# Scan products on GpSimd and one four-wide tile for the convolution's sample state in a decoder step

## Chip, cores and metric

One Trainium2 chip, one core of it. The metric is the device time of one execution in microseconds (us); the time before is the median of three runs.

## The reference

One inference step of two layers in float32, for 512 prompt positions and 8 sample tokens (T = 520 columns together). Layer 0 is a Mamba-2 mixer (SSD), layer 1 differential attention; each has a squared-ReLU MLP behind it. What the change touches is the depthwise convolution of the sample tokens and the chunked scan of the prompt:

```python
xpad = jnp.concatenate([buf, xbc], axis=1)        # buf: the last 3 raw rows
acc = b + sum(xpad[:, k:k + length] * w[k] for k in range(4))
conv_state = xpad[:, -3:]                          # an output
...
xg = x * dt[..., None]                             # 4 chunks of 128 positions
a_cum = jnp.cumsum(a * dt, axis=-1)
decay = jnp.exp(jnp.where(causal, a_cum[..., :, None] - a_cum[..., None, :], -jnp.inf))
y_diag = jnp.einsum('bcgls,bcgrls,bcsgrp->bclgrp', cb, decay, xg)
decay_end = jnp.exp(a_cum[..., -1:] - a_cum)
states = jnp.einsum('bcsgn,bcgrs,bcsgrp->bcgrpn', bc, decay_end, xg)
```

There are 32 heads in 4 groups of 8. The final state of the scan (`pssm`), the last three raw rows of the prompt (`pconv`) and those of each sample token (`sconv`) are outputs too.

## The kernel before

It is written by hand: each engine has its own list of instructions, and semaphores order them across engines. Weights stream from memory in 216 blocks of 512 KB through a ring of five (`raw`, `RAW` = 5). ScalarE makes the high half of a block (`highs`, L812), VectorE the low half (`split`, L1109), and TensorE does three products per pair of halves. A tile is one block's worth of output rows, 48 matmuls of 260 columns.

The order of stages: load and normalise x; 24 tiles of the x/B/C projection, each convolved on VectorE (with a small dt product between the fourth and the fifth tile); the chunked scan; the z projection beside the sample tokens' state update; then the out-projection, MLP, attention, MLP. During the scan no weight block is used.

**The scan** goes over four groups `g`, eight heads `k` each, in pairs `n`. Per group:
- TensorE turns x (`x_turn`) chunk by chunk, and VectorE multiplies it by dt into `xdt` (`x_dt(g, c)`, four chunks, one operand in PSUM); chunks 0 and 1 are made at the end of the group before. `x_decayed` multiplies `xdt` by the decay to the chunk's end into `xde` (both in SBUF), which feeds the four state matmuls (L551).
- `masked_adt(k)` makes `uH` and `uL` (uadtH, uadtL: the triangle times head k's a*dt, high and low part, 128x512), two buffers. It waits until the head two before has been summed. TensorE's `seg_sum(k)` (L524 to L534) sums them into PSUM, ScalarE takes the exponential (`decay`, L874), `decayed_cb(k)` multiplies it by the masked C*B product `cbm` (both in SBUF), and TensorE forms the diagonal part from it (L564).
- VectorE carries the state over the chunks in `hst`: one copy from PSUM (L1263), three products with the chunk decay (SBUF only, L1266), three additions (one operand in PSUM). TensorE forms the off-diagonal part from it (L570), and `ssd_out(n)` puts both into yT by three instructions, the last of which (L1239) reads SBUF only.

VectorE's order in a group: `masked_cb`, `masked_adt` of head 0, `x_dt` 2 and 3, `masked_adt` of head 1, `x_decayed`, then each `decayed_cb(k)` followed by `masked_adt(k + 2)`, with the state's steps and `ssd_out` between them. VectorE waits for `fin_out`, the landing of the group before's `pssm`, ahead of its first write to `hst`.

**The sample state.** `cin` (three old rows per token) is loaded by one transfer, ScalarE writes the new raw column into `xnew` (L844), and VectorE's `sample_conv` reads both. In the first group of the scan VectorE copies the last two of `cin` and `xnew` into `cout` (L1278, L1279), which is sent out as `sconv`.

**SyncE** issues every transfer, on one queue, in the order of its list: constants, x, the first five blocks, `cin`, the page table, then the blocks from the sixth on, each when its place in the ring is free. After the projection come `pconv`, `pssm` of each group, and `sconv` behind the first of them. GpSimd has 74 instructions in the whole kernel, among them products of the normalisations (L392, L397, L403) and of the attention's pages (L412, L415); it does nothing in the scan.

Of the kernel before, what the change touches and what calls it, by code (L numbers as in the profile page):

```python
# [10 lines left out]
ALU = mybir.AluOpType  # L11
# [49 lines left out]
def build(nc, wblk, wdt, x_t, pvec, consts, rope, ssm_in, conv_in, kcache, vcache, ptab,  # L61
# [63 lines left out]
    zq = at("zq", [P, 2, T], q0 + 32960)  # L125
    rg = at("rg", [P, NG, T], O_F)
    s0 = O_HID + 49152
    cin = at("cin", [P, NCONV, NB, 3], s0)
    xnew = at("xnew", [P, NCONV, NB], s0 + 2304)
    xsm = at("xsm", [P, NCONV, NB, 4], s0 + 3072)  # L130
    cout = at("cout", [P, NCONV, NB, 3], s0 + 3072)
    xsc = at("xsc", [P, NCONV, NB], s0 + 6144)
    pcv = at("pcv", [P, NCONV, 3], s0 + 6912)
    slr = at("slr", [P, P], s0 + 7200, F32R)
# [101 lines left out]
    osq_s, on_mm, on_rd, or_s, ox_s, ohi, olo, cf_s, p1_s = (sem(n) for n in (  # L236
        "o_sq", "o_mm", "o_sum_read", "o_r", "o_normed", "o_hi", "o_lo", "coefs_ready", "map1_scaled"))
    pw_s = sem("page_products")
    cs_s = sem("convstate_ready")
    st_out, fin_out, kv_out, y_out = sem("conv_rows_out"), sem("final_state_out"), sem("kv_out"), sem("y_out")  # L240
    hs_out = [sem("hs_out0"), sem("hs_out1")]
    block = ctx.enter_context(nc.Block())
# [54 lines left out]
    def _(sp):  # L297
# [7 lines left out]
        sp.dma_start(wdr[:, :, :], wdt).then_inc(in_par, 16)  # L305
        for s in range(2, RAW):
            sp.dma_start(raw[:, s, :], wblk[s, :, :]).then_inc(raw_in[s], 16)
        sp.dma_start(cin[:, :, :, :], conv_in).then_inc(cs_in, 16)
        sp.dma_start(ptile[:, :], ptab).then_inc(pt_in, 16)

        def stream(a, b):
# [6 lines left out]

        sp.wait_ge(cv, NCONV)
        sp.dma_start(pconv, pcv[:, :, :]).then_inc(st_out, 16)  # L320
        for g in range(NG):
            sp.wait_ge(h_s, NCH * (g + 1))
            sp.dma_start(pssm[:, g, :], hst[:, NCH - 1, :]).then_inc(fin_out, 16)
            if g == 0:
                sp.wait_ge(cs_s, 1)
                sp.dma_start(sconv, cout[:, :, :, :]).then_inc(st_out, 16)

        sp.wait_ge(y_s, NPAIR)
        sp.wait_ge(fin_out, 16 * NG)
# [56 lines left out]
    @block.gpsimd  # L386
    def _(pool):
        def scale_output(p):

            pool.wait_ge(rp_s, p + 1)  # L390
            for m in range(KT):
                pool.tensor_tensor(fT[:, m, :], fT[:, m, :], rpost[:, :], ALU.mult).then_inc(fr_s, 1)  # L392

        pool.wait_ge(r0, 1)
        pool.wait_ge(hg_s, KT)
        for t in range(1, KT, 2):
            pool.tensor_tensor(sq8[:, t, :], fT[:, t, :], rpre[:, :], ALU.mult).then_inc(ax[1], 1)  # L397


        for q in range(NPAIR):  # L400
            if q % 3:
                pool.wait_ge(g_r, q // 4 + 1)
                pool.tensor_tensor(yT[:, q, :], yT[:, q, :], rg[:, q // 4, :], ALU.mult).then_inc(g_n[1], 1)  # L403
        for p in range(3):
            scale_output(p)
            if p == 1:
                pool.wait_ge(sa_s, 1)
                for b in range(NB):
                    one, two = vtile[:, 2 * b % 4, :, :], vtile[:, (2 * b + 1) % 4, :, :]
                    for pg, x in enumerate((one, two)):  # L410
                        pool.wait_ge(vp_in[(2 * b + pg) % 4], 16 * (b // 2 + 1))
                        pool.tensor_tensor(x, x, satt[:, pg, :].rearrange("p (h b) -> p h b", h=AH)[:, :, b:b + 1]  # L412
                                           .broadcast_to([P, AH, P]), ALU.mult).then_inc(pw_s, 1)
                    pool.wait_ge(pw_s, 2 * b + 2)
                    pool.tensor_tensor(one, one, two, ALU.add).then_inc(pv_s, 1)  # L415
        scale_output(3)
# [377 lines left out]
    def _(sc):  # L794
# [42 lines left out]
        for m in range(NCONV):  # L837
            sc.wait_ge(blk, m + 1)
            if m >= 2:
                sc.wait_ge(cv, m - 1)  # L840
            g = 2 * (m % 2)
            A(xr[:, m % 2, 3:3 + HALF], G[g][:, 0:HALF], ACT.Copy).then_inc(xr_in, 1)
            A(xr[:, m % 2, 3 + HALF:3 + SEQ], G[g + 1][:, 0:SEQ - HALF], ACT.Copy).then_inc(xr_in, 1)
            A(xnew[:, m, :], G[g + 1][:, SEQ - HALF:HALF], ACT.Copy).then_inc(taken, 1)  # L844
            highs(m + 1 + HIS)
            if m:
                silu_tile(m - 1)
            if m == 6:

                sc.wait_ge(dt_u, 1)  # L850
                sc.preload_act_table_set(LN_EXP)
                own(A(dtl[:, :], dtu[:, :], ACT.Abs))
                own(A(dtl[:, :], dtl[:, :], ACT.Exp, scale=-1.0))
                A(dtl[:, :], dtl[:, :], ACT.Ln, bias=misc[0:32, 9:10]).then_inc(dt_l, 1)
            elif m == 12:
                sc.wait_ge(dtx_mm, 1)
                A(dtx[:, :, :].rearrange("p q b -> p (q b)"), W[1][:, 0:P], ACT.Copy).then_inc(dtx_s, 1)
            elif m == 16:
                sc.wait_ge(dex_mm, 1)
                sc.wait_ge(sda_s, 1)  # L860
                A(dex[:, 0:2, :].rearrange("p q b -> p (q b)"), W[3][:, 0:2 * P], ACT.Exp)
                A(dex[:, 2, :], dex[:, 2, :], ACT.Exp).then_inc(dex_s, 1)
# [236 lines left out]
    def _(v):  # L1099
# [54 lines left out]
        def sample_conv(a, b):  # L1154

            v.wait_ge(taken, b)
            for k in range(4):
                own(TT(xsm[:, a:b, :, k], cin[:, a:b, :, k] if k < 3 else xnew[:, a:b, :],
                       pc("conv_w", 24 * k + a, b - a).unsqueeze(2).broadcast_to([P, b - a, NB]), ALU.mult))
            own(v.tensor_reduce(xsc[:, a:b, :], xsm[:, a:b, :, :], AXX, ALU.add))  # L1160
            TT(xsc[:, a:b, :], xsc[:, a:b, :], pc("conv_b", a, b - a).unsqueeze(2).broadcast_to([P, b - a, NB]),
               ALU.add).then_inc(scv, 1)
# [53 lines left out]
                own(ins) if k < 3 else ins.then_inc(cv, 1)  # L1216
            split(m + 1 + HIS)
        v.wait_ge(dex_s, 1)
        def masked_adt(k):
            if k >= 2:  # L1220
                v.wait_ge(sg_mm, k - 1)
            for dst, src in ((uH, adH), (uL, adL)):
                TT(dst[:, k % 2, :].rearrange("p (c l) -> p c l", c=NCH),  # L1223
                   cst[:, C_UP:C_UP + 1, :].broadcast_to([P, NCH, P]),
                   src[:, :].bitcast(F32).rearrange("p (c h) -> p c h", c=NCH)[:, :, k:k + 1]
                   .broadcast_to([P, NCH, P]), ALU.mult).then_inc(ua_s, 1)

        def x_decayed(g):
            for c in range(NCH):
                v.wait_ge(xd_s, g * NCH + c + 1)  # L1230
                TT(r8(xde[:, c, :]), r8(xdt[:, c, :]), hb(deb, c, g), ALU.mult).then_inc(xe_s, 1)

        def ssd_out(n):

            v.wait_ge(eb_s, n + 1)
# [5 lines left out]
        for g in range(NG):  # L1241
            if g:
                masked_cb(g)
            masked_adt(8 * g)
            x_dt(g, 2)
            x_dt(g, 3)
            masked_adt(8 * g + 1)
            x_decayed(g)

            def decayed_cb(k):  # L1250
                v.wait_ge(sg_s, k + 1)
                TT(dec[:, k % 4, :], dec[:, k % 4, :], cbm[:, :, :].rearrange("p c l -> p (c l)"), ALU.mult
                   ).then_inc(md_s, 1)
                if k % 8 < 6:
                    masked_adt(k + 2)

            decayed_cb(8 * g)
            if g:
# [15 lines left out]
                ssd_out(n - 1)  # L1274
            if g == 0:
                sample_conv(17, NCONV)
                v.wait_ge(scv, 3)
                own(v.tensor_copy(cout[:, :, :, 0:2], cin[:, :, :, 1:3]))  # L1278
                v.tensor_copy(cout[:, :, :, 2], xnew[:, :, :]).then_inc(cs_s, 1)  # L1279
            if g + 1 < NG:  # L1280
                x_dt(g + 1, 0)
                x_dt(g + 1, 1)
# [394 lines left out]
```

## Time and profile before

| | |
|---|---|
| Median of 3 runs | 1738.83 us (1738.35 to 1739.07) |
| Profiled execution, its own time | 1738.35 us |
| its span in the profile | 1736.6 us |
| TensorE (PE) busy | 1552.7 us, 89% of the span |
| VectorE (DVE) busy | 1028.8 us, 59% |
| ScalarE (ACT) busy | 655.3 us, 38% |
| GpSimd (POOL) busy | 127.0 us, 7% |
| Mean granted TensorE clock | 0.943 of full speed |

Busy times are of the whole span; which engine sets the pace differs from stage to stage. Matmul rows are pipelined, so their durations overlap. A row in order of time gives the start and the duration in us, the engine, line, operation, output<-inputs and the count of merged instructions, and in brackets how long the engine had been idle and what ended that.

### The profile page before, as it was taken

How to read it: one execution, taken by the hardware profiler on the slowest of the kernel's cores; microseconds unless marked ns; L12 is line 12 of the kernel's file. 1: busy time of each engine (PE TensorE's matmuls, PEld its weight loads, DVE VectorE, ACT ScalarE, POOL GpSimd, SP SyncE). 2: the span in 40 equal slices, each digit the busy share in tenths (PEclk: the TensorE clock that was granted, in tenths of full speed). 3: DMA queues.
4: the chain of work that ended last, by engine and by line, in shares of the span. 5: the costliest groups of instructions: out<-in, count | busy, mean ns of one | idle time of the engine just before them, and what ended most of it. 6: DMA issues, size and time to landing. Idle time of an engine off the chain costs nothing.

```text
span 1736.6 us, 28516 instructions
## 1 busy us (share of the span) xinstructions
PE 1552.7 (89%) x11978; PEld 1461.3 (84%) x11978; DVE 1028.8 (59%) x1421; ACT 655.3 (38%) x1301; POOL 127.0 (7%) x74
## 2 busy tenths in 40 slices
PE   6999788997896999999996999966686999999995
PEld 6999556996796999999995999833376999999994
DVE  6677999899625543244346447988945543234444
ACT  4434222798424432133224322345544432123220
POOL 1000000001202000000002000043402000000002
PEclk8999999998897999999997999968888999999997
DMA  4222000465121222222221232523111222222221
GB/s 157 86 85 86 27 7 13 156 226 202 56 91 49 98 86 98 86 97 90 94 96 51 94 126 97 198 94 117 55 37 61 85 86 98 88 96 93 91 85 50
DMA packets 44195, 160.08 MB, mean 92 GB/s; under 512 B 5026, under 2 KB 5410, under 8 KB 43810
## 3 DMA queue, kind: packets, MB, share of 16 engines
q1 hardware_dynamic: 44066, 158.25, 26.6%
q8 instruction: 95, 1.56, 0.4%
q14 instruction: 34, 0.28, 0.1%
HBM read 142.07 MB, written 16.16 MB: 91 GB/s over the span
## 4 chain that ended last, share of the span: by engine, by line
PE 49%; issue 25%; DVE 21%; ACT 2%; DMA 2%; POOL 1%; SPq 0%; POOLq 0%; DVEq 0%; ACTq 0%
PE GP L422 14%; PE GP L424 14%; PE GP L423 14%; DVE hT L1344 2%; DVE wL L1109 1%; PE GP L564 1%; DVE misc L1492 1%; DVE kq L1445 1%; DVE hs L1297 1%; POOL fT L392 1%; DVE hc L1300 1%; DVE yss L1301 1%; DVE misc L1503 1%; PE GP L570 1%; DVE uadtH L1223 1%
## 5 line engine op out<-in xcount | busy, mean ns | idle before, releaser
L422 PE MATMUL GP<-aH,wH 128*128 128x260 f32 x1920 | 553.4, 288 | 46.7 <-DVE aL L1339 35.1
L424 PE MATMUL GP<-aH,wL 128*128 128x260 f32 x1920 | 549.1, 286 | 0.0
L423 PE MATMUL GP<-aL,wH 128*128 128x260 f32 x1920 | 547.6, 285 | 0.0
L422 PE MATMUL GP<-hidH,wH 128*128 128x260 f32 x1536 | 439.4, 286 | 4.3 <-DVE hidL L1312 4.3
L424 PE MATMUL GP<-hidH,wL 128*128 128x260 f32 x1536 | 435.2, 283 | 0.0
L423 PE MATMUL GP<-hidL,wH 128*128 128x260 f32 x1536 | 434.0, 283 | 0.0
L422 PEld LDWEIGHTS GP<-aH,wH 128*128 128x128 f32 x1920 | 368.1, 192 | 51.8 <-issue 38.0
L1109 DVE TENSOR_TENSOR wL<-wraw,wH 128x1024 fp32r<-128x1024 f32 x216 | 265.1, 1228 | 195.5 <-ACT wH L812 195.0
L423 PEld LDWEIGHTS GP<-aL,wH 128*128 128x128 f32 x1920 | 368.4, 192 | 0.1
L424 PEld LDWEIGHTS GP<-aH,wL 128*128 128x128 f32 x1920 | 368.2, 192 | 0.0
L812 ACT ACTIVATE wH<-wraw 128x1024 fp32r<-128x1024 f32 x216 | 229.0, 1060 | 291.3 <-PE GP L424 290.5
L422 PEld LDWEIGHTS GP<-hidH,wH 128*128 128x128 f32 x1536 | 290.6, 189 | 6.1 <-issue 3.8
L423 PEld LDWEIGHTS GP<-hidL,wH 128*128 128x128 f32 x1536 | 290.4, 189 | 0.3
L424 PEld LDWEIGHTS GP<-hidH,wL 128*128 128x128 f32 x1536 | 290.3, 189 | 0.0
L1380 DVE TENSOR_TENSOR rsq<-rel 128x520 f32<-128x520 f32 x64 | 44.8, 700 | 178.5 <-ACT rel L992 178.5
L392 POOL TENSOR_TENSOR fT<-fT,rpost 128x520 f32<-128x520 f32 x32 | 50.9, 1623 | 925.6 <-ACT rpost L802 925.6
L991 ACT ACTIVATE rel<-GP 128x260 f32<-128x260 f32 x64 | 24.8, 388 | 229.4 <-PE GP L424 229.4
L1215 DVE SCALAR_TENSOR_TENSOR cacc<-xr,pv,cacc 128x512 f32<-128x512 f32 x72 | 54.1, 752 | 2.6
L1046 ACT ACTIVATE probs<-GP,misc 128x128 f32<-128x128 f32 (+3 forms) x64 | 33.1, 521 | 56.5 <-DVE misc L1493 56.5
L1328 DVE TENSOR_TENSOR acc<-acc,sqt 128x520 f32<-128x520 f32 x28 | 19.6, 700 | 58.2 <-ACT sqt L962 57.7
L1344 DVE SCALAR_TENSOR_TENSOR hT<-fT,pv,hT 128x520 f32<-128x520 f32 x32 | 42.6, 1356 | 14.6 <-POOL fT L392 14.6
L412 POOL TENSOR_TENSOR vtile<-vtile,satt 128x1024 f32<-128x1024 f32 x16 | 32.4, 2032 | 257.2 <-ACT snb L1081 197.2
(255 smaller groups left out, 1670.6 us busy)
## 6 DMA issues: line engine op xcount, KB each, us to landing
wraw<-wblk SPq DMA_DIRECT2D x216, 512.0 KB, 3.3
hs<-ssm_in SPq DMA_DIRECT2D x16, 512.0 KB, 3.7
sssm<-hs SPq DMA_DIRECT2D x16, 512.0 KB, 3.3
ktile<-kcache SPq DMA_DIRECT2D x16, 512.0 KB, 3.6
vtile<-vcache SPq DMA_DIRECT2D x16, 512.0 KB, 4.4
hT<-x_t SPq DMA_DIRECT2D x4, 520.0 KB, 6.3
kt_out<-kT SPq DMA_DIRECT2D x1, 2080.0 KB, 11.0
vt_out<-vT SPq DMA_DIRECT2D x1, 2080.0 KB, 10.0
```

The lines of the kernel that those rows point to most:

```text
L392: pool.tensor_tensor(fT[:, m, :], fT[:, m, :], rpost[:, :], ALU.mult).then_inc(fr_s, 1)
L412: pool.tensor_tensor(x, x, satt[:, pg, :].rearrange("p (h b) -> p h b", h=AH)[:, :, b:b + 1] .broadcast_to([P, AH, P]), ALU.mult).then_inc ...
L422: pe.matmul(out, lh, rh, start=first, stop=False)
L423: pe.matmul(out, lh, rl, start=False, stop=False)
L424: return pe.matmul(out, ll, rh, start=False, stop=last)
L812: A(wH[:, j % HIS, :], raw[:, j % RAW, :], ACT.Copy).then_inc(w_hi, 1)
L991: A(rel[:, m % 2, HV[0]], G[gb][:, 0:HALF], ACT.Relu)
L1046: A(pr[:, n % 4, j, 0:w], G[2 * (n % 2) + j][:, 0:w], ACT.Exp, scale=QK_SCALE, bias=misc[:, 20 + 2 * (n % 2) + j:21 + 2 * (n % 2) + j], ac ...
L1109: TT(wL[:, j % RAW, :], raw[:, j % RAW, :], wH[:, j % HIS, :].bitcast(F32), ALU.subtract).then_inc(w_lo, 1)
L1215: ins = STT(a, xr[:, m % 2, k:k + SEQ], pc("conv_w", 24 * k + m), a, ALU.mult, ALU.add)
L1344: STT(hT[:, m, :], fT[:, m, :], pc(gpost, m), hT[:, m, :], ALU.mult, ALU.add).then_inc(h_n, 1)
L1380: TT(rsq[:, m % 2, :], rel[:, m % 2, :], rel[:, m % 2, :], ALU.mult).then_inc(u_sq, 1)
```

## The change

`masked_adt` and `x_decayed` move from VectorE's list into GpSimd's: 64 and 16 instructions. GpSimd does per group the masked products of heads 0 and 1, then the four `xde` products, then heads 2 to 7. `cin`, `xnew` and `cout` give way to one tile `xs4` of four values per token: the transfer in writes values 0 to 2, ScalarE writes value 3, and the transfer out reads values 1 to 3. The two copies into `cout` and their semaphore go. `sconv` is now issued ahead of the first `pssm`, behind `pconv`, once the last tile has been taken from PSUM.

```diff
-    cin = at("cin", [P, NCONV, NB, 3], s0)
-    xnew = at("xnew", [P, NCONV, NB], s0 + 2304)
+    xs4 = at("xs4", [P, NCONV, NB, 4], s0)
     xsm = at("xsm", [P, NCONV, NB, 4], s0 + 3072)
-    cout = at("cout", [P, NCONV, NB, 3], s0 + 3072)
@@ sync
-        sp.dma_start(cin[:, :, :, :], conv_in).then_inc(cs_in, 16)
+        sp.dma_start(xs4[:, :, :, 0:3], conv_in).then_inc(cs_in, 16)
...
         sp.dma_start(pconv, pcv[:, :, :]).then_inc(st_out, 16)
+        sp.wait_ge(taken, NCONV)
+        sp.dma_start(sconv, xs4[:, :, :, 1:4]).then_inc(st_out, 16)
         for g in range(NG):
             sp.wait_ge(h_s, NCH * (g + 1))
             sp.dma_start(pssm[:, g, :], hst[:, NCH - 1, :]).then_inc(fin_out, 16)
-            if g == 0:
-                sp.wait_ge(cs_s, 1)
-                sp.dma_start(sconv, cout[:, :, :, :]).then_inc(st_out, 16)
@@ gpsimd
+        def masked_adt(k):
+            if k >= 2:
+                pool.wait_ge(sg_mm, k - 1)
+            for dst, src in ((uH, adH), (uL, adL)):
+                pool.tensor_tensor(dst[:, k % 2, :].rearrange("p (c l) -> p c l", c=NCH),
+                                   cst[:, C_UP:C_UP + 1, :].broadcast_to([P, NCH, P]),
+                                   src[:, :].bitcast(F32).rearrange("p (c h) -> p c h", c=NCH)[:, :, k:k + 1]
+                                   .broadcast_to([P, NCH, P]), ALU.mult).then_inc(ua_s, 1)
+
+        pool.wait_ge(in_par, 32)
+        pool.wait_ge(adt_s, 1)
+        pool.wait_ge(dex_s, 1)
+        for g in range(NG):
+            masked_adt(8 * g)
+            masked_adt(8 * g + 1)
+            for c in range(NCH):
+                pool.wait_ge(xd_s, g * NCH + c + 1)
+                pool.tensor_tensor(r8(xde[:, c, :]), r8(xdt[:, c, :]), hb(deb, c, g), ALU.mult).then_inc(xe_s, 1)
+            for k in range(8 * g + 2, 8 * g + 8):
+                masked_adt(k)
@@ scalar
-            A(xnew[:, m, :], G[g + 1][:, SEQ - HALF:HALF], ACT.Copy).then_inc(taken, 1)
+            A(xs4[:, m, :, 3], G[g + 1][:, SEQ - HALF:HALF], ACT.Copy).then_inc(taken, 1)
@@ vector
-                own(TT(xsm[:, a:b, :, k], cin[:, a:b, :, k] if k < 3 else xnew[:, a:b, :],
+                own(TT(xsm[:, a:b, :, k], xs4[:, a:b, :, k],
...
-        def masked_adt(k):
...
-        def x_decayed(g):
...
-            masked_adt(8 * g)
             x_dt(g, 2)
             x_dt(g, 3)
-            masked_adt(8 * g + 1)
-            x_decayed(g)
...
-                if k % 8 < 6:
-                    masked_adt(k + 2)
...
-                v.wait_ge(scv, 3)
-                own(v.tensor_copy(cout[:, :, :, 0:2], cin[:, :, :, 1:3]))
-                v.tensor_copy(cout[:, :, :, 2], xnew[:, :, :]).then_inc(cs_s, 1)
```

## Rows read from the trace of the kernel before

**Rows 1.** The page's VectorE line: busy tenths in 40 equal slices of the span.
```profile
DVE  6677999899625543244346447988945543234444
```

**Rows 2.** Busy by stretch: PE, PEld, DVE, ACT, POOL, granted clock, DMA share, GB/s.
```profile
212.00:243.00 31.00, 24.12 (x122) 16.69 (x122) 30.12 (x51) 6.84 (x12) 0.00 (x0) 0.94 0.05 18
243.00:274.00 31.00, 25.35 (x139) 18.10 (x137) 29.70 (x50) 6.35 (x11) 0.00 (x0) 0.94 0.03 10
```

**Rows 3.** VectorE in order of time, 211 to 252 us.
```profile
211.36 0.37 DVE L1278 COPY cout<-cin 128x384 f32<-128x384 f32 x1
...
216.91 1.28 DVE L1168 TENSOR_TENSOR xdt<-WP,dtt 128x512 f32<-128x512 f32 x2
...
223.52 0.68 DVE L1263 COPY hst<-GP 128x512 f32<-128x512 f32 x1
...
238.35 0.68 DVE L1223 TENSOR_TENSOR uadtL<-cst,adtL 128x512 fp32r<-128x512 f32 x1
...
250.40 1.28 DVE L1168 TENSOR_TENSOR xdt<-WP,dtt 128x512 f32<-128x512 f32 x2
```

**Rows 4.** TensorE in order of time, same stretch.
```profile
217.74 0.77 PE L524 MATMUL WP<-uadtH,slr 128*128 128x512 f32 x1 [3.80 <-DVE xdt L1168]
...
230.51 0.94 PE L570 MATMUL GP<-bcT,hst 128*128 128x128 f32 x6 [1.61 <-DVE hst L1267]
```

**Rows 5.** One group of VectorE instructions by line and form.
```profile
L1223 DVE TENSOR_TENSOR uadtH<-cst,adtH 128x512 fp32r<-128x512 f32 x32 | 21.8, 682 | 0.1
```

**Rows 6.** GpSimd lines: min/median/max duration in ns, first and last start.
```profile
L412 POOL TENSOR_TENSOR vtile<-vtile,satt x16: 1908/1912/2482, 1143.8 to 1251.5; 128x1024 f32<-128x1024 f32 x16
...
L392 POOL TENSOR_TENSOR fT<-fT,rpost x32: 1277/1732/1753, 543.4 to 1731.0; 128x520 f32<-128x520 f32 x32
```

**Rows 7.** GpSimd, then VectorE, in order of time after 543 us.
```profile
543.36 12.74 POOL L392 TENSOR_TENSOR fT<-fT,rpost 128x520 f32<-128x520 f32 x8 [96.78 <-ACT rpost L802]
...
544.67 3.46 DVE L1344 SCALAR_TENSOR_TENSOR hT<-fT,pv,hT 128x520 f32<-128x520 f32 x2 [2.52 <-POOL fT L392]
```

**Rows 8.** GpSimd, then VectorE, in order of time after 1149 us.
```profile
1149.96 4.09 POOL L412 TENSOR_TENSOR vtile<-vtile,satt 128x1024 f32<-128x1024 f32 x2
1154.13 2.34 POOL L415 TENSOR_TENSOR vtile<-vtile 128x1024 f32<-128x1024 f32 x1
...
1152.41 0.42 DVE L1491 TENSOR_TENSOR GP<-GP,cst 128x256 f32<-128x256 f32 x1
...
1154.18 2.31 DVE L1503 TENSOR_TENSOR misc<-misc 128x2 f32<-128x2 f32 x1
```

**Rows 9.** DMA from 179 to 182 us: 40 slices of 75 ns, and packets.
```profile
GB/s 0 0 0 0 0 0 0 0 0 0 0 0 0 0 0 0 0 0 0 0 50 196 189 58 0 0 0 0 0 0 0 0 0 0 0 0 0 0 0 0
DMA packets 144, 0.04 MB, mean 12 GB/s; under 512 B 144, under 2 KB 144, under 8 KB 144
```

**Rows 10.** SyncE's queue in order of time at 179 us.
```profile
179.70 0.34 SPq L320 DMA_DIRECT2D pconv<-pcv  x1
```

**Rows 11.** DMA from 8 to 20 us: busy tenths in 40 slices of 0.3 us.
```profile
DMA  9899999999999999999998999999963100000000
```

**Rows 12.** DMA issues: size, and median us to landing.
```profile
wraw<-wblk SPq DMA_DIRECT2D x216, 512.0 KB, 3.3
...
pssm<-hst SPq DMA_DIRECT2D x4, 256.0 KB, 2.4
...
sconv<-cout SPq DMA_DIRECT2D x1, 288.0 KB, 2.1
```

**Rows 13.** ScalarE, then TensorE, in order of time: sixth weight block, sixth tile.
```profile
44.70 1.08 ACT L812 ACTIVATE wH<-wraw 128x1024 fp32r<-128x1024 f32 x1
...
49.84 0.39 ACT L842 ACTIVATE xr<-GP 128x260 f32<-128x260 f32 x1 [3.55 <-PE GP L424]
...
61.09 0.28 PE L422 MATMUL GP<-aH,wH 128*128 128x260 f32 x1
```

**Rows 14.** Stretch of slow clock after TensorE's wait (columns as in Rows 2).
```profile
24.00:29.60 5.60, 5.60 (x26) 5.32 (x26) 5.60 (x9) 3.18 (x5) 0.56 (x1) 0.50 0.00 0
```

More of the change, by code:

```diff
@@ L238, in build @@
     pw_s = sem("page_products")
-    cs_s = sem("convstate_ready")
     st_out, fin_out, kv_out, y_out = sem("conv_rows_out"), sem("final_state_out"), sem("kv_out"), sem("y_out")
@@ L1218, in _ @@
         v.wait_ge(dex_s, 1)
-        def masked_adt(k):
[L1220 to L1226, printed above, removed]
-        def x_decayed(g):
-            for c in range(NCH):
-                v.wait_ge(xd_s, g * NCH + c + 1)
-                TT(r8(xde[:, c, :]), r8(xdt[:, c, :]), hb(deb, c, g), ALU.mult).then_inc(xe_s, 1)
         def ssd_out(n):
```

## The prediction

> **What bounds the kernel now.** I read the page's slices first: VectorE is above nine tenths in only two stretches, and the first begins at the fifth slice, after the x/B/C projection [rows 1]. That is the chunked scan, four head groups long. The stretches of its second and third groups show VectorE 30.12 and 29.70 us busy of 31, TensorE 24.12 and 25.35, GpSimd nothing [rows 2]. VectorE in order of time then gives the period of a group: the copy of the last two chunks into `xdt` (`x_dt(g, 2)` and `x_dt(g, 3)`) begins at 216.91 in one group and at 250.40 in the next, 33.5 us later [rows 3]. TensorE waits at two places in it: 3.80 us at the head, for VectorE's `xdt`, and 1.61 us for the state `hst` [rows 4]. So in the scan VectorE ends last, and TensorE stands close behind it: 31 us with 24 to 25 busy. Outside the scan TensorE is the bound, and VectorE's time there is worth nothing to this change.
>
> **What goes to GpSimd.** In each of the four groups 16 masked products (`masked_adt`, eight heads, high and low) and four `xde` products leave VectorE. One lasts 682 ns, and two back to back 1.28 us, so each holds VectorE for 0.60 us [rows 3, 5]; 20 of them are 12.0 us per group, 48 us in all. VectorE would fall to about 18 us of a 33.5 us group. Nothing like 48 us can come back, since TensorE has about 25 us of work per group [rows 2] in a fixed order.
>
> What does one cost on GpSimd? No row has 512 elements. A two-tensor product of 520 elements takes at least 1277 ns and 1732 in the median; one of 1024 elements with a broadcast factor takes 1908 at least [rows 6]. Half of 1908 plus a bit of fixed time is 1.05 us, the low bound for these (their factor is broadcast too); 1.28 us is the middle.
>
> The high bound comes from both engines working at once. Eight products of GpSimd took 12.74 us, and inside them VectorE's first two instructions, which read two tensors of SBUF, took 3.46 us, 1.73 each [rows 7] (alone such an instruction of 512 elements is 0.68 [rows 5]). They take turns: one of each per 1.7 us. A VectorE product of two elements per partition that began beside a GpSimd addition of 2.34 us lasted 2.31 us, while one that had one operand in PSUM took 0.42 us inside GpSimd's 4.09 us [rows 8]. So in this trace an instruction of VectorE with both inputs in SBUF waits for GpSimd's, one with an input in PSUM doesn't. The Trainium skill (SBUF — State Buffer, "Who interferes with whom") gives this as an exclusive lock on a shared read port, held for the whole instruction; by it a pair would cost 1.28 and 0.60, that is 1.88 us, where the row has 1.7. It speaks against the change: work moved off VectorE comes back as waiting.
>
> Of VectorE's remaining instructions of a group, 15 have both inputs in SBUF: eight `decayed_cb`, three products of `hst`, four last additions of `ssd_out`. Now I walk through one group, from the end of `x_dt(g, 3)`. Before: 216.91 + 1.28 = 218.2 to the end of the last masked product, 238.35 + 0.68 = 239.0: 20.8 us of head; from there to the end of the next `x_dt(g, 3)`, 250.40 + 1.28 = 251.7: 12.7 us of tail [rows 3]. After: GpSimd has two `xde` and twelve masked products left in the head, 14 instructions (the first four masked ones and two `xde` are done ahead). At 1.05 us that is 14.7, plus 0.42 (1.7 less 1.28) for each of some 11 VectorE instructions that come between: 19.3 us. At 1.70 throughout it is 23.8. I take 1.45, the middle between free and taking turns, as both occur: 20.3 us. The tail keeps TensorE's last sums, the exponential, `decayed_cb`, two `ssd_out`, `masked_cb` and four `x_dt`. It loses two masked products (1.2 us) and what is queued in front of the last `decayed_cb` (about 1 us), and gains about 0.6 us of waiting for GpSimd: 11.1. Together 31.4, a gain of 2.1 us per group, 8.4 in all. Ends: 1.05 us and a shorter wait for the state give at best 28.7 us (a gain of 4.8, 19 in all; TensorE's work allows no more). At 1.70 the sum is 34.9, a loss of 1.4, 6 in all.
>
> The first group also starts sooner, because GpSimd has made its masked products during the projection and one pair (1.2 us) no longer stands in front of `x_dt(0, 2)`: 1 us. VectorE loses the two copies into `cout`; they begin at 211.36 and 211.76, and what follows them starts at 211.94: 0.6 us [rows 3]. ScalarE's copy into `xs4` has the same elements at a stride: nothing. **Scan: 10 us less.**
>
> **The two transfers.** `xs4` has four values per token, so the transfer in writes, and the transfer out reads, runs of three values (12 bytes) where `cin` and `cout` had 2,304 bytes per partition. That is 24 x 8 runs x 128 partitions = 24,576 runs, each way. No row has such a transfer. Low end: the runs don't matter, and it takes the 2.1 us of today's `sconv` [rows 12]. The nearest row is `pconv`: 128 packets of 288 bytes and 16 small ones. In the two full slices the queue moved about 190 GB/s, which is 0.66 packets per ns, 1.5 ns per packet; over all four slices (0.3 us) it is 144 packets, 2.1 ns each [rows 9]. If the number of packets counts and not the bytes, 24,576 of them take 37 us by the first and 51 us by the second. I take 44, since the nearest transfer by packet size decides and I can't tell which of its two rates would last. The Trainium skill (DMA: Bandwidth & Descriptors, the row on a strided last dimension) says that a non-contiguous pattern becomes a descriptor per element, and VectorE: DVE Perf Modes, "The three transpose paths", puts an element-wise transfer at 19 times 1309 ns for 128 x 128 elements: an estimate of 1.5 ns per element, 37 us here; by that the stalls below would nearly vanish.
>
> Who is queued behind them? All transfers go through SyncE's one queue. **In:** the first loads fill the engines until about 16.5 us [rows 11]; then the runs take until 60.5. The sixth weight block is issued at 32.6 today and ScalarE makes its high half at 44.70 [rows 13]; it would now land 3.3 us [rows 12] after the runs, at 63.8. ScalarE stands at it in order, so the high half (1.08) and the three copies of tile 3 (0.39 and its two fellows, 0.8 together) follow, and TensorE's sixth tile, which starts at 61.09 today [rows 13], can start at 65.8: 4.7 us late. At 37 us it is hidden (58.7 us), at 51 it is 11.7 late. After such a wait TensorE ran at 1.2 GHz (granted 0.50) for 5.6 us [rows 14], which is worth half of it: 3 us more. The later blocks come in time, as the ring of five refills at 3.3 us or less per block against 5.7 us of matmuls.
>
> **Out:** `sconv` is issued behind `pconv`, at 179.70 + 0.34 = 180.1 [rows 10], and `pssm` of the first group stands behind it. VectorE waits for that one (`fin_out`) ahead of its first `hst` copy in the second group, at 223.52 now [rows 3], about 219.8 with what the scan has gained by then (2.1 + 1 + 0.6). The runs end at 224.1, `pssm` lands 2.4 us later [rows 12], 226.5: 6.7 us late, and the whole scan with it. At 37 us nothing is late, at 51 it is 13.7. Removing `cs_s` itself saves nothing.
>
> **Sum.** The profiled execution took 1738.35 us (span 1736.6, 1.75 around it), 0.5 below the median of the three runs, 1738.83. 1738.35 - 10 + 4.7 + 3 + 6.7 = 1742.8; I forecast **1743**.
>
> **Rivals.** *Both transfers hidden, faster:* at 37 us or less per transfer nothing waits and the scan's 10 us remain: 1728 (1718 with the scan's best end). For it: the full slices, 1.5 ns per packet; the first group's slack is 43 us. It decides below 39 us per transfer. *The short runs cost more than any row shows:* the writes of 12 bytes into memory, or both ways, at twice my price (88 us): one way 44 us more, 1787; both ways 1831. Against it: no row. *The port turns the gain around:* 1.70 us per GpSimd product, and 15 waits of VectorE of up to 1.1 us per group: 16.5 us against the 12 saved, 18 us more over four groups, 1756 with hidden transfers. Against it: GpSimd isn't always busy when VectorE comes. *The gains and stalls cancel* (transfers at 39 to 42 us): 1735 to 1742.
>
> **Chances.** My forecast's case (41 to 51 us per transfer) 0.30; hidden transfers 0.30; costlier runs 0.18; the port 0.10; cancelling 0.12. A change of 0.2%, 3.5 us, is about what a measurement can tell from none. Faster: 0.30 and 0.03 of the cancelling case; same: its other 0.09 and 0.05 of the forecast's case; slower: the rest of that (0.25), 0.18 and 0.10, so 0.33, 0.14, 0.53. Range: from between the forecast of the hidden case and its best end, 1722, to the one-way doubled case, 1795. The likeliest case alone spans 1737 to 1757.
>
> **What would show it.** `xs4<-conv_in` and `sconv<-xs4` landing 40 us or more after issue, with some 24,600 packets each in the totals; the first wait of TensorE at the sixth tile, near 61 us, ended by the low half of a weight block; VectorE idle before the second group's `hst` copy. In the later groups: `x_dt` pairs 31.4 us apart, GpSimd's masked products between 1.05 and 1.7 us, `decayed_cb` well above 0.68. I am wrong if the transfers land in a few us, or if the groups' period grows.

## The result and the profile after

The changed kernel takes 1787.83 us (median of 4 runs, 1785.55 to 1789.57). The kernel before took 1738.59 us beside it (4 runs, 1730.12 to 1739.07). The ratio is 1.0294, with a 95% interval from 1.0261 to 1.0328. It is slower by about 49 us. That lies in the predicted range (1722 to 1795), and slower was the likeliest of the three outcomes, but it is 45 us above the forecast of 1743. The profiled execution took 1786.33 us, with a span of 1784.6.

The page of the kernel after (VectorE's and GpSimd's slices to be read against [rows 1]) shows the place at once. VectorE and GpSimd are both at zero in the sixth slice (223 to 268 us):

```profile
PE 1553.0 (87%) x11978; PEld 1462.0 (82%) x11978; DVE 1009.8 (57%) x1339; ACT 656.2 (37%) x1301; POOL 223.7 (13%) x154
...
DVE  6677706989952744224433735998863743234434
...
POOL 1001605700300200000000200023311100000002
...
DMA packets 93091, 160.08 MB, mean 90 GB/s; under 512 B 54179, under 2 KB 54563, under 8 KB 92707
```

The DMA issues name the cause (the tile `xs4` is called `xs` in the trace; columns as in [rows 12]). The two strided transfers have the same size and the same number of runs, and one lasts four times as long as the other (and part of the shorter one is waiting behind the first loads: the dense `cin` took 10.2 us at the same place):

```profile
wraw<-wblk SPq DMA_DIRECT2D x216, 512.0 KB, 3.2
...
pssm<-hst SPq DMA_DIRECT2D x4, 256.0 KB, 2.4
...
xs<-conv_in SPq DMA_DIRECT2D x1, 288.0 KB, 23.6
sconv<-xs SPq DMA_DIRECT2D x1, 288.0 KB, 95.6
```

SyncE's queue in order of time, to be read against [rows 10], then VectorE's copies into `hst` and its `x_dt(g, 2)` and `x_dt(g, 3)` pairs, against [rows 3]:

```profile
180.12 0.35 SPq L317 DMA_DIRECT2D pconv<-pcv  x1
180.51 0.63 SPq L319 DMA_DIRECT2D sconv<-xs  x1
197.50 66.20 SPq L322 DMA_DIRECT2D pssm<-hst  x1
```
```profile
214.85 1.29 DVE L1185 TENSOR_TENSOR xdt<-WP,dtt 128x512 f32<-128x512 f32 x2
...
278.02 0.69 DVE L1261 COPY hst<-GP 128x512 f32<-128x512 f32 x1 [59.81 <-DMA pssm<-hst]
...
302.95 1.29 DVE L1185 TENSOR_TENSOR xdt<-WP,dtt 128x512 f32<-128x512 f32 x2
...
333.97 1.29 DVE L1185 TENSOR_TENSOR xdt<-WP,dtt 128x512 f32<-128x512 f32 x2
...
360.39 0.28 DVE L1281 TENSOR_TENSOR sdx<-ssdY,dtx 128x128 f32<-128x128 f32 x1
```

The first `pssm` lands 80.5 us after 197.50, behind `sconv`. Most of that is SyncE itself: its issuing instruction, 0.34 us in the kernel before, takes 66.20 us, until 263.7, when 363 short packets are left. VectorE waits 59.81 us for the landing, and the waits of the stretch show the rest of the chip behind VectorE (engine, line, what it waited for; total us, times, longest):

```profile
DVE hst L1261 <- DMA pssm<-hst: 59.8, 1, 59.8
PE GP L581 <- DVE hst L1261: 56.7, 1, 56.7
```

The last row of VectorE above, `sdx`, ends the scan. The same row before:

```profile
313.88 0.28 DVE L1286 TENSOR_TENSOR sdx<-ssdY,dtx 128x128 f32<-128x128 f32 x1
```

So the scan ends 46.5 us later, at 360.39. This adds up as follows. The second group's `hst` copy would have begun at 278.02 - 59.81 = 218.2, where it began at 223.52 before [rows 3]: 5.3 us gained. Then the wait: 59.8. From the copy to `sdx` it is 82.4 us instead of 90.4: 8.0 gained. Behind the scan 1.5 us are lost. The sum is 48.0, and the two profiled executions differ by 48.0. Some 4 us of the 13.3 gained are work that the others did during the wait: in a kernel without the wait (below) the same distance is 86.5 us, not 82.4, and the scan ends 8.3 us earlier than before.

### The profile page after: what moved, and what is told of

Same layout as the page of the kernel before. It is cut to its first block, busy times and chain, and to the rows that moved or that the text cites. A ratio compares the mean times of both kernels' runs of the same rounds, so it can differ in the third digit from the quotient of the medians.

```text
span 1784.6 us, 28516 instructions
## 1 busy us (share of the span) xinstructions
PE 1553.0 (87%) x11978; PEld 1462.0 (82%) x11978; DVE 1009.8 (57%) x1339; ACT 656.2 (37%) x1301; POOL 223.7 (13%) x154
## 2 busy tenths in 40 slices
DMA packets 93091, 160.08 MB, mean 90 GB/s; under 512 B 54179, under 2 KB 54563, under 8 KB 92707
## 3 DMA queue, kind: packets, MB, share of 16 engines
q8 instruction: 95, 1.56, 0.4%
## 4 chain that ended last, share of the span: by engine, by line
PE 46%; issue 25%; DVE 21%; another core or an unknown queue 3%; ACT 2%; DMA 2%; POOL 2%; SPq 0%; POOLq 0%; DVEq 0%; ACTq 0%
PE GP L439 14%; PE GP L441 14%; PE GP L440 13%; DVE hT L1339 2%; DVE wL L1126 1%; DVE misc L1487 1%; DVE kq L1440 1%; DVE hs L1292 1%; POOL fT L388 1%; DVE aL L1334 1%; DVE hc L1295 1%; DVE yss L1296 1%; DVE probs L1504 1%; DVE osq L1545 1%
## 5 line engine op out<-in xcount | busy, mean ns | idle before, releaser
L439 PE MATMUL GP<-aH,wH 128*128 128x260 f32 x1920 | 553.3, 288 | 46.5 <-DVE aL L1334 35.5
L581 PE MATMUL GP<-decay,xdt 128*64 128x128 f32 x256 | 33.9, 283 | 61.2 <-DVE hst L1261 56.7
L581 PEld LDWEIGHTS GP<-decay,xdt 128*64 128x64 f32 x256 | 26.8, 139 | 71.2 <-issue 68.0
L891 ACT ACTIVATE decay<-WP 128x512 f32<-128x512 f32 x32 | 19.1, 598 | 122.1 <-PE WP L551 122.1
L400 POOL TENSOR_TENSOR uadtH<-cst,adtH 128x512 fp32r<-128x512 f32 x32 | 40.1, 1252 | 175.7 <-ACT dex L879 113.1
```

Of the source, the lines that this page charges most:

```text
L400: pool.tensor_tensor(dst[:, k % 2, :].rearrange("p (c l) -> p c l", c=NCH), cst[:, C_UP:C_UP + 1, :].broadcast_to([P, NCH, P]), src[:, :]. ...
L439: pe.matmul(out, lh, rh, start=first, stop=False)
L581: ins = pe.matmul(G[n % 2][64 * e:64 * e + 64, c * P:(c + 1) * P], xdt[:, c, (2 * q + e) * 64:(2 * q + e) * 64 + 64], dec[:, k % 4, c * P: ...
```

## The experiments

The first four kernels ran on one chip beside the kernel before (1735.87 us, 9 runs), the next four beside 1735.7 us (13 runs), the last two beside 1734.11 us (13 runs). Ratios are to that.

### Half the change: the products on GpSimd, the old tiles

```diff
 gpsimd:
+        masked_adt, x_decayed as in the change
 sync, scalar, vector: cin, xnew, cout and the order of sconv stay as before
```

> The kernel before with the scan's 80 products on GpSimd and nothing else of the change; cin, xnew, cout and their transfers stay. Theory (the loss is the transfer out, GpSimd's part is a gain): the later groups of the changed kernel are 31.0 us apart where they were 33.5, so four groups give 10 us less, about 1729 us, ratio 0.994. Rival (the port turns the gain around): 1740 us or more.

Measured: 1728.57 us (1726.94 to 1729.09), ratio 0.9956 (0.9939 to 0.9972). The move is worth 7.3 us, as the theory had it. The scan's end moves from 313.88 to this:

```profile
305.42 0.28 DVE L1288 TENSOR_TENSOR sdx<-ssdY,dtx 128x128 f32<-128x128 f32 x1
```

### The other half: the tile alone

```diff
+    xs4 = at("xs4", [P, NCONV, NB, 4], s0)   # and its transfers, as in the change
 masked_adt and x_decayed stay in VectorE's list
```

> The changed kernel with the 80 products back on VectorE: only the four-wide tile, its two transfers and their place in the queue remain of the change. Theory: VectorE waits for the first pssm behind the transfer out as before; it lands near 277 us and the second group's first hst copy would come at about 221 us, so some 56 us are lost less 0.6 of copies: about 1794 us. Rival (part of the loss comes from GpSimd): 1780 us or less.

Measured: 1790.83 us (1788.79 to 1794.03), ratio 1.0323 (1.0306 to 1.0341): 55 us lost. The profile has the same two transfers, 23.8 and 96.3 us, and the same single wait:

```profile
DVE hst L1259 <- DMA pssm<-hst: 55.4, 1, 55.4
```

So the whole loss is the tile's, and it is this one wait; the theory holds, and the rival does not. The halves nearly add up: -7.3 + 55.0 = 47.7, where the change lost 49.2. The wait is 4.4 us shorter here because VectorE comes to it later.

### The same strided transfer out, on another queue

`sconv` is issued from ScalarE's list, and so travels on its queue. Nothing of SyncE's is queued behind it.

```diff
 sync:
-        sp.dma_start(sconv, xs4[:, :, :, 1:4]).then_inc(st_out, 16)
 scalar:
+        sc.wait_ge(taken, NCONV)
+        sc.dma_start(sconv, xs4[:, :, :, 1:4]).then_inc(st_out, 16)
         silu_tile(NCONV - 1)
```

> The changed kernel with the transfer out issued from ScalarE's list at the same time, so that the first pssm does not stand behind it in SyncE's queue. Theory (only the order in one queue costs): the transfer still takes 80 to 100 us, pssm lands in a few us, no wait at the hst copy, about 1728 us. Rival (the engines are held by the short packets whichever queue they come from): pssm lands late again and the time stays above 1770 us. Second rival: ScalarE itself is held at its issue.

Measured: 1744.39 us (1739.62 to 1748.54, 6 runs), ratio 1.005 (1.0032 to 1.0068). The packets stand under a queue of their own, and `pssm`, which lands in 2.3 us where nothing is in its way, now takes 31.5 in the median of three (view of the transfers, 172 to 300 us). The two rows of `sconv` and `pconv` share a semaphore, so the view gives the later landing to the wrong one: 94.7 us after `pconv`'s issue at 180.06 is 274.8, and that is taken here as the strided transfer's end, 98.9 us after its own issue:

```profile
q10 hardware_dynamic: 24592, 0.29, 110.9%
...
pssm<-hst SPq DMA_DIRECT2D x3, 256.0 KB, 31.5
...
sconv<-xs ACTq DMA_DIRECT2D x1, 288.0 KB, 35.4
pconv<-pcv SPq DMA_DIRECT2D x1, 36.0 KB, 94.7
```
```profile
175.90 0.64 ACTq L879 DMA_DIRECT2D sconv<-xs  x1
```
```profile
DVE hst L1261 <- DMA pssm<-hst: 18.5, 2, 10.8
```

Neither theory nor rival fits whole: the first had 1728 us, the rival over 1770. ScalarE is not held (0.64 us for its issue), and SyncE's issues of `pssm` take 0.33 us again in place of 66.20. The wait falls from 59.8 us to 18.5 in two pieces, and the time by 43 us. So about two thirds of the wait came from standing in one queue, the held issue included. The remainder doesn't: `pssm` is also slow beside the short runs of another queue. Whether they meet at the DMA engines or on the way into memory no run separates. The Trainium skill (DMA: Bandwidth & Descriptors, "Issuing engines are not separate DMA queues") says that all queues run on the same 16 engines and interleave; with that the trace agrees: 31.5 against 2.3 us.

### Nothing strided on the way out

The whole tile is sent as it lies, 384 KB, and the oldest value is dropped when the results are laid out on the host. The transfer in stays strided.

```diff
-        sp.dma_start(sconv, xs4[:, :, :, 1:4]).then_inc(st_out, 16)
+        sp.dma_start(sconv, xs4[:, :, :, :]).then_inc(st_out, 16)
```

> The changed kernel with the whole tile of four values sent out, 3,072 bytes per partition in one run, into an output of four values of which the first is dropped as the results are laid out. Theory (the number of runs is the cost): the transfer lands in 2 to 3 us as the old one did, no wait at the hst copy, about 1728 us. Rival (its place ahead of pssm costs by itself): above 1735 us.

Measured: 1728.34 us (1723.35 to 1729.34), ratio 0.9949 (0.993 to 0.9967). `sconv` lands in 2.4 us although it moves a third more bytes, and no wait for `pssm` is left, so the place ahead of `pssm` costs nothing by itself. It equals the kernel with the products alone (1728.57), which has no strided transfer at all. So the strided transfer in costs nothing that can be measured. Its second group's `hst` copy and the end of its scan:

```profile
219.14 0.69 DVE L1261 COPY hst<-GP 128x512 f32<-128x512 f32 x1 [0.53 <-PE GP L568]
...
305.62 0.28 DVE L1281 TENSOR_TENSOR sdx<-ssdY,dtx 128x128 f32<-128x128 f32 x1
```

The stretches of the second and third groups, against [rows 2]:

```profile
212.00:243.00 31.00, 26.06 (x150) 18.85 (x150) 27.96 (x34) 6.96 (x12) 25.32 (x20) 1.00 0.03 9
243.00:274.00 31.00, 26.59 (x159) 19.68 (x157) 27.95 (x33) 7.55 (x13) 25.33 (x20) 1.00 0.02 9
```

### What makes the transfer out slow

Three kernels move the same `xs4` values. In the first the 12-byte runs go to memory, but each to a block of 64 bytes of its own:

```diff
-        sp.dma_start(sconv, xs4[:, :, :, 1:4]).then_inc(st_out, 16)
+        sp.dma_start(sconv[:, :, :, 0:3], xs4[:, :, :, 1:4]).then_inc(st_out, 16)
 # sconv is (P, NCONV, NB, 16) in memory
```

> The changed kernel with the output of the sample rows laid out at 64 bytes per token, so that the transfer out still has 24,576 runs of 12 bytes but no two of them in the same 64 bytes of memory. Theory A (a short write into memory costs by itself): the transfer takes 90 to 100 us as before, time about 1787 us. Theory B (neighbouring short writes into the same stretch of memory wait for each other): it takes 15 to 40 us, no wait at the hst copy, about 1730 us.

In the second they don't go to memory but to a dense tile on the chip, which is then sent in one piece, behind the first `pssm`:

```diff
-        sp.wait_ge(taken, NCONV)
-        sp.dma_start(sconv, xs4[:, :, :, 1:4]).then_inc(st_out, 16)
         for g in range(NG):
             sp.wait_ge(h_s, NCH * (g + 1))
             sp.dma_start(pssm[:, g, :], hst[:, NCH - 1, :]).then_inc(fin_out, 16)
+            if g == 0:
+                sp.wait_ge(scv, 3)
+                sp.dma_start(cout[:, :, :, :], xs4[:, :, :, 1:4]).then_inc(cs_s, 16)
+                sp.wait_ge(cs_s, 16)
+                sp.dma_start(sconv, cout[:, :, :, :]).then_inc(st_out, 16)
```

> The changed kernel with the runs taken off the way out: the tile's values 1 to 3 go by a transfer inside SBUF into a dense tile (24,576 runs of 12 bytes, source and destination both SBUF), and that tile goes out in one run per partition; both stand behind the first pssm, as the old transfer out did. Theory (writing short runs into memory is the dear part): the transfer within SBUF takes 14 to 25 us like the one in, time about 1729 us. Rival (reading short runs from the strided tile is the dear part): 80 us or more, and the second pssm lands late.

In the third the tile is turned, so that what the transfer skips lies between blocks of 24 values and not after every third one. A run is then 96 bytes, and there are 3,072 of them each way:

```diff
-    xs4 = at("xs4", [P, NCONV, NB, 4], s0)
+    xs4 = at("xs4", [P, NCONV, 4, NB], s0)
...
-        sp.dma_start(xs4[:, :, :, 0:3], conv_in).then_inc(cs_in, 16)
+        sp.dma_start(xs4[:, :, 0:3, :], conv_in).then_inc(cs_in, 16)
...
-        sp.dma_start(sconv, xs4[:, :, :, 1:4]).then_inc(st_out, 16)
+        sp.dma_start(sconv, xs4[:, :, 1:4, :]).then_inc(st_out, 16)
```

> The changed kernel with the tile laid out as four rows of eight tokens, so that both transfers have runs of 96 bytes, 3,072 of them each way; inputs and outputs are laid out to fit. Theory (each run costs 3.9 ns out and 0.6 ns in, whatever its length): the transfer out takes about 12 us plus 2 of fixed time, well inside the 38 us of slack, about 1728 us. Rival (cost by bytes written in short runs): 90 us again, 1787 us.

Measured: 1730.08 us and 1729.0 us (one run each), and for the third 1727.08 us (1725.73 to 1731.46, 10 runs), ratio 0.9951 (0.9937 to 0.9966). The first fits theory B, with 41.4 us just above its 15 to 40; the second its theory, with 16.7 us; the third took 4.5 us where 14 were expected. The transfers, from the DMA issues of the three kernels in this order:

```profile
sconv<-xs SPq DMA_DIRECT2D x1, 288.0 KB, 41.4
```
```profile
cout<-xs SPq DMA_DIRECT2D x1, 288.0 KB, 16.7
sconv<-cout SPq DMA_DIRECT2D x1, 288.0 KB, 2.1
```
```profile
xs<-conv_in SPq DMA_DIRECT2D x1, 288.0 KB, 11.5
sconv<-xs SPq DMA_DIRECT2D x1, 288.0 KB, 4.5
```

In the last two VectorE does not wait for `pssm`. In the first it does, for about 3 us: SyncE's issue of `pssm` is held here too, for 22.00 us, `pssm` lands 25.4 us after 196.26, at 221.7, and there the `hst` copy begins. The view puts its 4.69 us down to TensorE, whose state product was done about 3 us earlier, if it came as in the third kernel, where the copy began at 218.74. The scan still ends at 304.76 against the third kernel's 304.11: a wait of 3 us costs well under 1.

```profile
196.26 22.00 SPq L322 DMA_DIRECT2D pssm<-hst  x1
```
```profile
221.66 0.69 DVE L1261 COPY hst<-GP 128x512 f32<-128x512 f32 x1 [4.69 <-PE GP L568]
```

Per run of 12 bytes that is 95.6 us / 24,576 = 3.9 ns in the change, 1.7 ns with a block of 64 bytes to itself, and 0.7 ns (16.7 us) between two tiles on the chip. Reading such runs out of the tile is therefore not what costs. Writing them to memory is, and more than half of that goes away with a block of 64 bytes for each. That layout changes three things at once (no two runs share 64 bytes, each begins on a multiple of 64, and they are spread over 5.3 times the memory), and no run tells them apart; nor is it shown which part of the memory's path does this. The two prices from the first two kernels rest on one execution each. The Trainium skill (DMA: Bandwidth & Descriptors, "Why small descriptors are slow (HBM only)") says that transfers within the chip don't suffer from small descriptors, and its table of specifications that below 512 bytes a read-modify-write is done. The first agrees with 0.7 against 3.9 ns, but short reads from memory cost only 0.6 here (below), so that in this case it is the writes alone that are dear; of the second the difference between 3.9 and 1.7 ns is at most a hint.

### The low half of the masked products on ScalarE

The windows of the kernel that sends four wide leave ScalarE at 7 us of 31, while VectorE has 28 and GpSimd 25. So the low half goes to ScalarE, as four scaled copies of 128 columns per head; GpSimd keeps the high half and `xde`. `sconv` is sent four wide.

```diff
 scalar:
+        def low_adt(k):
+            if k >= 2:
+                sc.wait_ge(sg_mm, k - 1)
+            for c in range(NCH):
+                ins = A(uL[:, k % 2, c * P:(c + 1) * P], cst[:, C_UP, :], ACT.Copy,
+                        scale=adL[:, c * 32 + k:c * 32 + k + 1].bitcast(F32))
+            ins.then_inc(ul_s, 1)
...
                     A(dec[:, k % 4, :], W[k % 2][:, :], ACT.Exp).then_inc(sg_s, 1)
+                    if k + 2 < NH_SSD:
+                        low_adt(k + 2)
```

> The kernel out_four_wide with the low masked products made by ScalarE, in four pieces of 128 columns with the factor as scale; the high ones and xde stay on GpSimd, which has 12 products per group in place of 20. ScalarE is busy about 10 of 31 us per group and takes 10 more. Theory (in the scan VectorE still loses up to 0.85 us per decayed_cb to GpSimd): fewer products there give 0.5 to 2 us per group, 1721 to 1726 us. Rival (ScalarE's exponential now comes later and sets the pace): 1730 us or more.

Measured: 1720.82 us (1720.08 to 1721.38), ratio 0.9918 (0.9894 to 0.9943), just below the 1721 to 1726 of the theory. The next group's `x_dt` pair comes after 29.6 us instead of 31.0, the one after it after 28.0. TensorE is at 27 to 28 us of 30 (columns as in [rows 2]); the low half of a head takes ScalarE 1.26 us, after its exponential:

```profile
200.00:230.00 30.00, 27.30 (x155) 19.67 (x153) 23.19 (x39) 16.22 (x45) 12.88 (x12) 0.94 0.03 9
230.00:260.00 30.00, 27.83 (x172) 21.13 (x172) 24.64 (x35) 18.37 (x51) 14.45 (x13) 1.00 0.03 10
```
```profile
216.12 0.60 ACT L904 ACTIVATE decay<-WP 128x512 f32<-128x512 f32 x1 [5.28 <-PE WP L553]
216.61 1.26 ACT L889 ACTIVATE uadtL<-cst,adtL 128x128 fp32r<-128x128 f32 x4
```

A second kernel asks what is left of GpSimd's share then. It has the same low half on ScalarE, and the high half and `xde` back on VectorE.

```diff
 gpsimd:
-        masked_adt and x_decayed
 vector:
+        masked_adt (high half alone) and x_decayed, at their old places
```

> Low masked products on ScalarE, the high ones and the xde products back on VectorE, GpSimd idle in the scan, sconv sent four wide. It asks what GpSimd's share is worth once ScalarE has the low half. VectorE then has 12 products of 0.60 us more per group than in low_on_act (7.2 us), but no longer waits for GpSimd: there decayed_cb took 0.90 in the median and up to 1.33, against 0.68. Theory A (VectorE's list sets the pace): before, VectorE was 30.1 us busy of a 33.5 us group with 20 such products; 8 fewer (4.8 us) give a period of about 28.7 to 30, so as fast as low_on_act or faster, 1719 to 1723. Theory B (TensorE's order and ScalarE set it in low_on_act, and GpSimd's products are what made room there): the 12 products come back on the path at the head and between the decayed_cb steps, period near 31.5, 1727 to 1730.

Measured: 1727.09 us (1723.47 to 1727.81, 7 runs), ratio 0.9952 (0.9936 to 0.9969). The groups' period is 30.0 and 30.3 us, at the upper end of theory A's band and just above it, the time is in theory B's, and the scan ends at 300.96 against 297.27. Neither theory fits whole: GpSimd's 12 products per group are worth 3.7 us over the scan. The medians differ by 6.3 us; the rest arises behind the scan (4.0 us in the two profiled executions), in stages that the two kernels have in common, and stays unexplained. `decayed_cb` (eight per group; min, median, max in ns) shows the price of GpSimd's company, here in the kernel after and in this kernel, where GpSimd is idle:

```profile
L1252 DVE TENSOR_TENSOR decay<-decay,cbm x32: 678/1012/1561, 184.7 to 355.7; 128x512 f32<-128x512 f32 x32
```
```profile
L1263 DVE TENSOR_TENSOR decay<-decay,cbm x32: 677/683/694, 185.8 to 295.4; 128x512 f32<-128x512 f32 x32
```

### Both best parts together

The turned tile and the low half on ScalarE in one kernel.

> The two best parts together: xs4 laid out value by value, so that its transfers are runs of 96 bytes (3,072 each way, 1,152 bytes... per token block only where they must be), and the low masked products on ScalarE. If their gains are independent, the time is that of low_on_act, 1720.8, less what the layout gave against the four-wide kernel (1727.1 against 1728.3, which their intervals don't separate), so 1719 to 1721. If the small dense transfer still delays something, or ScalarE's work for the scan collides with the earlier taking of tiles, it is 1722 or more. The scan's period stays 29.6 us.

Measured: 1721.0 us (1718.57 to 1730.93, 7 runs), ratio 0.9931 (0.9908 to 0.9955). It equals the kernel before it, as the first reading expected: both transfers out are hidden, so the layout has nothing more to give. The best version found is 0.7 to 0.8% below the kernel before, and needs the dense way out and the low half on ScalarE.

## Why the prediction was off

The sign, the place and the chain of waits behind the transfer out were as forecast, the stall behind the transfer in did not occur; one price was far off, and it decides the time.

**The transfer out, the step that failed.** It was priced at 44 us, between 37 and 51, from the packets of `pconv` [rows 9], and lasted 95.6. The forecast's wait of 6.7 us was 59.8, which is 53.1 us more than its term and more than the whole difference between 1743 and 1786.33. The mechanism was right to the instruction: `pssm` behind `sconv` in SyncE's queue, VectorE at the second group's `hst` copy, the whole scan behind it. Not foreseen was that SyncE would be held at its next issue for 66.20 us. The price was wrong because the row was too far away. `pconv` has 128 packets of 288 bytes, and its 1.5 to 2.1 ns was taken as a price per packet for any packet. The experiments show that the price depends on where a short run goes: 3.9, 1.7 and 0.7 ns for the same runs. 12 bytes packed together in memory are the dearest of them. At 44 us the loss would likely have been smaller than 6.7, too: with 41.4 the wait was about 3 us and the scan ended only 0.7 us later than without. The number of runs was right: the packets of the page rose from 44,195 to 93,091, by 48,896, which is 2 x 24,576 less the dense rows that went. So there is one packet per run. The estimate in the prediction from the Trainium skill (VectorE: DVE Perf Modes, "The three transpose paths") is 1.5 ns per element, but it was multiplied by runs. There are 73,728 elements, and by that count the estimate is 112 us, above the 95.6 measured; the 37 us lie below it by a factor of 2.6. For the transfer in, either is far too much, and as the packets are one per run, the nearer figure proves nothing; the measurement decides.

**The transfer in.** It too was priced at 44 us, and from 16.5 us on. It landed at 7.69 + 23.6 = 31.3. The slices of the stretch from 7 to 33 us (0.65 us each) show why: the first loads fill the engines until about 16 us, and then the runs go at 20 GB/s, which is 12 bytes in 0.6 ns.

```profile
GB/s 410 427 411 375 418 409 403 394 438 406 416 410 410 333 96 31 31 23 20 20 20 20 20 20 20 20 20 20 20 20 20 20 20 20 10 2 25 0 221 372
```

Short runs read from memory and written to the tile cost a sixth of those written to memory. The sixth block was in place when ScalarE came to it, at 42.84, so the late sixth tile (4.7 us) and its slow clock (3 us) didn't occur. What did show, as at the transfer out, is that SyncE's next issue was held, for 20 us where it took 0.35 before, and nobody waited for it:

```profile
8.42 20.19 SPq L306 DMA_DIRECT2D ptile<-ptab  x1
```
```profile
42.84 1.07 ACT L829 ACTIVATE wH<-wraw 128x1024 fp32r<-128x1024 f32 x1
```

**The scan.** The period of a group was predicted at 31.4 us and is 31.0 (302.95 to 333.97). With nothing in its way (the kernel that sends four wide) the scan ends 8.3 us earlier, where 10 was predicted; the time gained is 7.5 (1735.87 - 1728.34). Inside the period two errors of the walk cancel. GpSimd in order of time after the `x_dt` pair at 302.95, third group:

```profile
303.72 2.05 POOL L413 TENSOR_TENSOR xde<-xdt,dex 128x512 f32<-128x512 f32 x2 [1.82 <-DVE xdt L1185]
305.73 1.50 POOL L400 TENSOR_TENSOR uadtH<-cst,adtH 128x512 fp32r<-128x512 f32 x1
307.19 1.04 POOL L400 TENSOR_TENSOR uadtL<-cst,adtL 128x512 fp32r<-128x512 f32 x1
...
320.27 1.49 POOL L400 TENSOR_TENSOR uadtL<-cst,adtL 128x512 fp32r<-128x512 f32 x1
321.73 1.50 POOL L400 TENSOR_TENSOR uadtH<-cst,adtH 128x512 fp32r<-128x512 f32 x1
323.18 1.05 POOL L400 TENSOR_TENSOR uadtL<-cst,adtL 128x512 fp32r<-128x512 f32 x1
```

VectorE, same stretch: the last instruction of an `ssd_out`, then the last four `decayed_cb` of the group:

```profile
318.06 1.33 DVE L1242 TENSOR_TENSOR ssdY<-ssdY,ebc 128x384 f32<-128x384 f32 x1
319.32 2.99 DVE L1252 TENSOR_TENSOR decay<-decay,cbm 128x512 f32<-128x512 f32 x2
...
324.57 2.98 DVE L1252 TENSOR_TENSOR decay<-decay,cbm 128x512 f32<-128x512 f32 x2
```

The head, from the end of `x_dt(g, 3)` at 304.24 to the end of the twelfth masked product at 321.76, is 17.5 us, where 20.3 was predicted. A product takes 1.04 us alone and about 1.5 beside VectorE, 1.23 in the mean of all 80 (98.1 us), and the prediction had taken 1.45. The tail is 31.0 - 17.5 = 13.5 us, where 11.1 was predicted: GpSimd goes on with the next group's four masked products there, and VectorE's last two `decayed_cb` instructions, 2.98 us together, run beside them. Two figures of that working don't hold by themselves. 1.45 is not the middle of 1.05 and 1.70, which is 1.38 and would have made the head 19.3 us. And the best end of 28.7 us, below which TensorE's work was to allow nothing, was passed by the 28.0 of the kernel with the low half on ScalarE.

**The port.** The turn-taking read from [rows 7, 8] is there, at a lower price. Where both engines have two SBUF inputs in a row, GpSimd's products begin every 1.46 us (320.27 to 321.73 and 321.73 to 323.18), with a `decayed_cb` in each: less than the 1.7 of [rows 7], and less than 1.04 + 0.60. The Trainium skill's exclusive lock (SBUF — State Buffer, "Who interferes with whom") holds here in kind: `decayed_cb` stays at 0.68 with GpSimd idle, and reaches 1.56 beside it. For the sum of the pair the measurement decides, 1.46. The rival in which this lock turns the gain around was wrong: the products alone gain 7.3 us.

**The rivals.** The one that came about is the second: short runs at twice the price, one way, 1787 us, chance 0.18. Its argument against itself was that no row shows it, and that is an absence of evidence and not evidence. It was near the number partly by luck, as its 1787 still held 7.7 us for the transfer in, which cost nothing, while the wait was 9.1 us longer than its 50.7 (88 us instead of 44, on top of 6.7). In the rival of the hidden transfers, the slack of 43 us runs from issue to the copy of the kernel before; with the prediction's own 219.8 for the copy and 2.4 us for the landing it is 37.

## What to carry to other kernels

Look at how the run of a transfer lies at both of its ends before its layout is changed: a tile that saves two copies of 0.37 and 0.29 us cost 55 us, because its rows went out three values at a time. Turn the tile or send the superfluous value along. And before a transfer is moved ahead in a queue, ask which engine waits for the next one in that queue: the old order, behind the first `pssm`, kept this queue free for it. The order alone would not have saved this tile, though. An estimate: issued at 197.9, right behind the first `pssm`, 95.6 us of short runs end at 293.5, and the second `pssm` lands at 295.9, where the kernel that sends four wide begins the third group's `hst` copy at 250.15, some 45 us earlier. No run shows this. A price from a row of another shape needn't bound anything (3.9 ns out and 0.6 in lie on both sides of the row's 1.5 to 2.1); when an unseen price decides the sign, its upper side deserves more than two chances in ten.

## What the runs showed of the hardware that I had not expected

- 24,576 runs of 12 bytes between memory and the chip: 3.9 ns each written packed into memory, 1.7 written with a pitch of 64 bytes, 0.6 read from memory, 0.7 from tile to tile. 3,072 runs of 96 bytes written to memory: 4.5 us, 1.5 ns each with the landing in it. So a longer run can be cheaper than a short one, not only per byte.
- A strided transfer of SyncE's held its next issue for 20.19 us (in) and 66.20 us (out, packed); with a pitch of 64 bytes it was 22.00. With 3,072 runs of 96 bytes the issue behind the transfer in took 8.77 us, and without strided runs 0.35. Whether it is the number of runs that holds it, or their speed, isn't separated.
- A slow transfer on one queue slows the transfers of another: `pssm` 31.5 instead of 2.3 us.
- Four scaled copies of 128 columns on ScalarE make 512 elements per partition in 1.26 us, less than the 1.5 us of a GpSimd product beside VectorE. VectorE's `decayed_cb` stays at 0.68 beside them.
